# Attention by whole heads, dummy matmuls ahead of waits, and page loads from two queues

### What is the reference?

```python
h = rms_norm(x, norm1_w) * (1 + sc1) + sh1
proj = h @ w_in                                     # D_MODEL 1024
u_pool, q_a, k_a, v_a, q_d, k_d, v_d, z, b_raw, a_raw = jnp.split(proj, ...)
y_pool = pool_mixer(u_pool, ...)                    # trailing windows 2, 4, 8, 16
o_a = moba_attention(q_a, k_all, v_all, pos0)       # 8 heads of 64, key blocks of 256
o_d = gated_delta_rule(q_d, k_d, v_d, g, beta, S0)  # 4 heads of 64
...
x = x + g1 * (jnp.concatenate([y_pool, o_a, o_d], -1) @ w_out)
# then x + g2 * (silu(h2 @ w_gate) * (h2 @ w_up)) @ w_down
```

### What does the change do?

The list is reordered. S, T and O of the eight heads become one step H per head, in which TensorE issues the scores of the next head, a number of dummy matmuls on the identity, the transposes of this head and the output of the last one; VectorE normalises this head and masks the next. W0, A4, KNORM, BA, XD, MX and others stand at other places. Dummy matmuls (keep_awake) are put ahead of further waits. The second half of each load of value pages for sequences 5 to 7 is issued by ScalarE in place of SyncE.

```diff
-    ORDER = ("W1 W2 QS W7 K0 CEXT W8 K1 QSUM W9 K2 QNORM W10 BA CONV AB W3 DSUM K3 W4 DNORM KSUM K4 GN W5 K5 GC GBC "
-             "KNORM ROWS KK KR W6 K6 VR TI A4 W0 K7 KROW L1 K8 M1 VROW N1 L2 K9 M2 N2 K10 TAILS L3 S0 M3 N3 B4 T0 K11 "
-             "A5 L4 S1 M4 N4 B5 S2 L5 T1 O0 T2 A6 K12 S3 B6 M5 O1 S4 A7 T3 O2 K13 N5 S5 B7 T4 O3 A8 K14 L6 OQ M6 S6 "
-             "B8 UA T5 O4 A9 K15 B9 O5 POOL XB OWN S7 UB DMAX XC UC T6 T7 DEXP O6 O7 UD V0 V1 V2 V3 F0 V4 XD MX MW0 "
-             "V5 V6 MW1 V7 VE MD").split()
+    ORDER = ("W1 W2 QS W7 K0 CEXT W8 K1 QSUM W9 K2 QNORM W10 CONV BA AB W3 DSUM K3 W4 DNORM KSUM K4 GN W5 K5 GC KNORM "
+             "GBC KR ROWS KK W6 K6 TI VR L1 K7 KROW W0 K8 M1 VROW N1 L2 K9 M2 TAILS N2 A4 L3 S K10 M3 N3 B4 H0 A5 K11 "
+             "L4 M4 N4 B5 H1 A6 H2 L5 K12 M5 N5 B6 A7 H3 K13 OQ B7 H4 A8 L6 K14 M6 B8 H5 A9 UA K15 B9 H6 POOL OWN XB "
+             "UB DMAX UC XC H7 UD DEXP HE V0 XD V1 MX V2 V3 V4 F0 MW0 V5 V6 MW1 V7 VE MD").split()
+    FIRST_SPLIT = 5
...
             def pool_maps():
+                keep_awake(3, 8)
...
             def att_turn(h):
                 b = opened(f"PT{h}", h % 2)
+                for _ in range((14, 8, 2, 16, 4, 4, 18, 6)[h]):
+                    mm(b[:, 0:P], ident[:, :], ident[:, :])
                 pe.wait_ge(sem("probs"), h + 1)
...
+            def att_head(h):
+                if h + 1 < H:
+                    att_scores(h + 1)
+                att_turn(h)
+                if h >= 1:
+                    att_out(h - 1)
...
             def dn_turn(s):
+                if s:
+                    keep_awake(4, 8)
...
             def dn_carry():
+                keep_awake(6, 5)
...
             def own_scores():
                 pe.wait_ge(sem("own_diag"), 1)
+                keep_awake(6, 6)
...
             def page_weights():
+                keep_awake(5, 8)
...
             def page_values(q):
                 if q == 0:
+                    keep_awake(4, 9)
                     pe.wait_ge(sem("p_ready"), 1)
...
+            def att_head(h):            # VectorE
+                if h >= 1:
+                    full(v, f"PT{h - 1}")
+                att_norm(h)
+                if h + 1 < H:
+                    att_mask(h + 1)
+                if h >= 2 and h % 2 == 0:
+                    att_take(h // 2 - 1)
...
+            def att_head(h):            # ScalarE
+                att_pT(h)
+                if h + 1 < H:
+                    att_exp(h + 1)
+
+            def value_pages(q):
+                if q + 2 == FIRST_SPLIT:
+                    a.wait_ge(sem("table_in"), 16)
+                if FIRST_SPLIT <= q + 2 < NS:
+                    for hf in range(HALVES):
+                        item = ("v", (q + 2, hf))
+                        load_pages(a, item, range(PGI // 2, PGI))
...
-                    load_pages(sp, it, range(PGI))
+                    load_pages(sp, it, range(PGI // 2 if kind == "v" and i[0] >= FIRST_SPLIT else PGI))
```

More of the change, by code:

```diff
@@ L331, in _ @@
         def _(pe):
-            open_banks, opened_at = set(), [0] * 8
             def opened(name, b, readers=1):
@@ L337, in opened @@
                     pe.wait_ge(bank_free[b], frees[b])
-                open_banks.add(b)
-                opened_at[b] = len(filled)
                 fills[b] += 1
@@ L347, in closed @@
             def closed(ins, name):
-                open_banks.discard(filled[name][0])
                 ins.then_inc(bank_full[filled[name][0]], 1)
@@ L352, in mm @@
                 return pe.matmul(out, lhsT, rhs, start=start, stop=stop, skip_group_check=True)
-            def idle(n):
-                b = min((b for b in range(8) if b not in open_banks), key=lambda b: opened_at[b])
-                keep_awake(b, n)
             def keep_awake(b, n):
@@ L552, in att_scores @@
             def att_scores(h):
-                if h == 0:
-                    pe.wait_ge(sem("v_rows"), 2)
-                    pe.wait_ge(sem("k_done"), 1)
                 c, r = h // 2, 64 * (h % 2)
@@ L579, in att_out, with att_start @@
                     last.then_inc(sem("att_even"), 1)
+            def att_start():
+                pe.wait_ge(sem("v_rows"), 2)
+                pe.wait_ge(sem("k_done"), 1)
+                att_scores(0)
+            def att_head(h):
[4 more added lines that the diff above has]
+                    att_out(h - 1)
             def dn_heads():
@@ L814, in _ @@
                 "L": dn_inner, "M": dn_outer, "TAILS": lambda _: tails(), "POOL": lambda _: pool_maps(),
-                "S": att_scores, "T": att_turn, "O": att_out, "Z": idle,
+                "S": lambda _: att_start(), "H": att_head, "HE": lambda _: att_out(H - 1),
                 "UA": lambda _: dn_values(), "UB": lambda _: state("state1", 0, 5, "vn", 1),
@@ L1066, in att_mask @@
             def att_mask(h):
-                if h >= 2:
-                    full(v, f"PT{h - 2}")
                 b = full(v, f"S{h}")
@@ L1085, in att_take, with att_first @@
                 freed(v.tensor_copy(mixT[:, PCH + c, 0:T], b[:, 0:T]), f"O{c}")
-            def att_out(h):
-                if h % 2:
-                    att_take(h // 2)
+            def att_first(_):
+                att_mask(0)
+            def att_head(h):
[6 more added lines that the diff above has]
+                    att_take(h // 2 - 1)
             def cw(i, c):
@@ L1410, in _ @@
                 "DNORM": key_norm, "GN": dn_heads, "GC": dn_cumulate, "GBC": dn_spread, "ROWS": dn_rows, "KK": dn_products,
-                "M": outer, "S": att_mask, "T": att_norm, "O": att_out, "POOL": pool_maps,
+                "M": outer, "S": att_first, "H": att_head, "HE": lambda _: att_take(H // 2 - 1), "POOL": pool_maps,
                 "UA": dn_values, "UB": dn_state, "UC": dn_carry, "UD": dn_out, "XB": step_spread,
@@ L1708, in mix_high @@
                 inc(a.activation(a_hi[:, :, 0:T], mixT[:, :, 0:T], ACT.Copy), "mix_hi")
+            def att_head(h):
[9 more added lines that the diff above has]
+                        load_pages(a, item, range(PGI // 2, PGI))
             go = {
+                "V": value_pages,
                 "W": project, "QS": query_root, "QSUM": lambda _: head_root("qss", 0, 1.0 / HD, "rootq"),
@@ L1714, in _ @@
                 "GC": chunk_decays, "GBC": decay_matrices, "TI": dn_turn, "N": dn_turn, "L": dn_inner, "UA": dn_values,
-                "UD": out_squares, "XD": out_roots, "S": att_exp, "T": att_pT, "A": ada_rows,
+                "UD": out_squares, "XD": out_roots, "S": lambda _: att_exp(0), "H": att_head, "A": ada_rows,
                 "DMAX": page_exps, "MX": mix_high, "MD": mix_high_decoding, "MW": w_high,
```

### Where does the old version spend its time?

One profiled execution on the slowest core, in us unless ns is written; L12 is line 12 of the kernel. 1 busy time (PEld: TensorE's weight loads), 2 busy tenths in 40 slices (PEclk: granted clock), 3 DMA queues, 4 the chain that ended last, 5 costly groups with the idle time before them and its releaser, 6 DMA issues.

```text
span 567.4 us, 9715 instructions
## 1 busy us (share of the span) xinstructions
PE 507.3 (89%) x3667; PEld 420.6 (74%) x3667; DVE 330.4 (58%) x508; ACT 171.1 (30%) x250; POOL 83.3 (15%) x150
## 2 busy tenths in 40 slices
PE   6979999897899788688884499999999999999997
PEld 4558676575778665365730089799999999999996
DVE  2623288469769859787426345568466655645531
ACT  2300211722014433320205013364434434333430
POOL 6800000000123628353020000000000000000000
PEclk7869998999599988889696589999999999999999
DMA  9996385467128994977759895686655655465201
GB/s 291 332 305 225 98 282 181 138 157 264 35 81 268 330 363 154 350 223 224 224 142 346 288 312 178 213 271 222 199 173 167 205 170 184 131 203 166 70 12 38
DMA packets 98917, 116.49 MB, mean 205 GB/s; under 512 B 6302, under 2 KB 81263, under 8 KB 98855
## 3 DMA queue, kind: packets, MB, share of 16 engines
q1 hardware_dynamic: 96674, 110.71, 60.5%
q0 software_dynamic: 1744, 4.04, 2.7%
q10 hardware_dynamic: 452, 1.13, 0.6%
HBM read 113.04 MB, written 2.99 MB: 204 GB/s over the span
## 4 chain that ended last, share of the span: by engine, by line
PE 72%; DVE 10%; DMA 7%; SPq 4%; issue 3%; ACT 3%; ACTq 1%; POOL 1%; DVEq 0%
PE bank L352 67%; DMA ring<-in_ada_w_dram 4%; SPq L267 2%; SPq L262 2%; DVE prod L935 2%; DMA vql<-q_rows_dram 1%; DVE cv L1138 1%; DVE s_all L1055 1%; DMA ring<-in_cache_v_dram 1%; PE bank L408 1%; PE bank L565 1%; DVE mats L935 1%; DVE smpT L935 1%; PE bank L394 1%; DVE cv L1140 0%
## 5 line engine op out<-in xcount | busy, mean ns | idle before, releaser
L352 PE MATMUL bank<-a_hi,w_part 128*128 128x264 f32 x832 | 152.1, 284 | 0.7 <-DVE a_lo L1452 0.7
L352 PEld LDWEIGHTS bank<-a_hi,w_part 128*128 128x128 f32 x832 | 128.7, 188 | 1.0 <-issue 0.9
L935 DVE TENSOR_TENSOR w_part<-ring,w_part 128x2048 fp32r<-128x2048 f32 (+1 forms) x36 | 80.3, 2233 | 78.1 <-ACT w_part L1703 78.1
L352 PE MATMUL bank<-a_lo,w_part 128*128 128x264 f32 x416 | 117.9, 283 | 0.0
L1703 ACT ACTIVATE w_part<-ring 128x2048 fp32r<-128x2048 f32 (+1 forms) x36 | 67.1, 1868 | 78.6 <-PE bank L352 76.9
L352 PE MATMUL bank<-hT,ring 128*128 128x264 f32 x352 | 85.0, 401 | 1.7 <-ACT proj L1543 1.7
L352 PEld LDWEIGHTS bank<-hT,ring 128*128 128x128 f32 x352 | 68.3, 197 | 16.6 <-issue 4.6
L352 PEld LDWEIGHTS bank<-a_lo,w_part 128*128 128x128 f32 x416 | 78.4, 189 | 0.1
L352 PE MATMUL bank<-hid_hi,w_part 128*128 128x264 f32 x352 | 64.9, 285 | 0.0
L352 PEld LDWEIGHTS bank<-hid_hi,w_part 128*128 128x128 f32 x352 | 54.5, 188 | 0.1
L352 PE MATMUL bank<-hid_lo,w_part 128*128 128x264 f32 x176 | 49.7, 282 | 0.0
(11 more groups left out here) (353 smaller groups left out, 607.9 us busy)
## 6 DMA issues: line engine op xcount, KB each, us to landing
ring<-in_ada_w_dram SPq DMA_DIRECT2D x24, 1024.0 KB, 10.2
ring<-in_cache_k_dram SPq DMA_DIRECT2D x64, 256.0 KB, 3.8
ring<-in_cache_v_dram SPq DMA_DIRECT2D x48, 256.0 KB, 3.5
ring<-in_w_in_dram SPq DMA_DIRECT2D x11, 1024.0 KB, 5.5
ring<-in_w_gate_dram SPq DMA_DIRECT2D x11, 1024.0 KB, 5.2
ring<-in_w_up_dram SPq DMA_DIRECT2D x11, 1024.0 KB, 5.1
ring<-in_w_down_dram SPq DMA_DIRECT2D x8, 1024.0 KB, 5.2
ring<-in_w_down_dram SPq DMA_DIRECT2D x4, 768.0 KB, 4.9
```

What stands on the lines that cost most here:

```text
L352: return pe.matmul(out, lhsT, rhs, start=start, stop=stop, skip_group_check=True)
L935: return v.tensor_tensor(out, a, b_, op)
```

### How fast was the old version?

| | before |
|---|---|
| median of 3 runs | 569.17 us (567.02 to 569.47) |
| profiled execution | 569.17 us, span 567.4 us |
| TensorE busy (PE) | 507.3 us (89%) |
| VectorE busy (DVE) | 330.4 us (58%) |
| ScalarE busy (ACT) | 171.1 us (30%) |
| moved by DMA | 116.49 MB, 205 GB/s on average |
| mean granted TensorE clock | 0.916 of full |

### What did the forecast say?

The prediction saw TensorE and VectorE alternating small steps to about 290 us, then transfer-bound page values, then full TensorE; 569 + 17 (unhidden dummies) - 7 (clock) - 3 (split loads) = 576 us, range 566 to 588.

### Did it help?

Slower: a run takes 2.6% more time than it did.

The changed kernel takes 582.67 us (median of 4 runs, 581.69 to 584.72) against 568.6 us of the kernel before in the same comparison: ratio 1.0263, 95% interval 1.0218 to 1.0308, so 14 us slower. The profiled execution took 583.75 us (span 582.0 us). TensorE is busy for 532.5 us where it was 507.3, and VectorE for 328.0 us where it was 330.4.

A forecast was written before the change was run, and what follows sets the result against it.

The forecast's parts named there:

- The head-wise order is worth about nothing either way: Attention: going head by head, with the next head's scores and mask issued ahead, was put at about no gain or loss.
- 37 us of dummies, about 20 hidden, 7 given back by the clock: 10 us: Ahead of the page values: 156 dummy matmuls, partly hidden in TensorE's waits, start the page values about 10 us later.
- The split loads give 3 us: Last page loads: issuing from two queues gains only 3 us, as two stretches already ran full at 333 to 341 GB/s.
- Whatever moves the start of the output projection moves the end: After the page values: TensorE is full to the end, so a shift of the projection's start shifts the kernel's end.

### Why the direction was right and the size and the reason were wrong

The forecast was 576 us with a range of 566 to 588, slower with a chance of 0.68; measured were 582.67 us. The direction held and the range held the time. The loss was 14 us where 7 were forecast, and it came from a term that the forecast had set to nothing. That both came out right was luck: the two terms that the forecast did count, dummies and split loads, came to a gain together. In the new order the kernel took 582.67 us with both and 584.53 us with neither.

**The main cause.** It is the sequence of the steps between the pooling maps and the cached value pages: XB (the one-token update of the delta rule is spread and summed) now stands behind OWN (the gates of the pages), XC (its products) behind UC (the carried state), and UD (the output of the delta rule) ahead of DEXP (the weights of the pages). With this stretch alone in its new sequence, and no dummies and no split loads, the kernel took 580.49 us against 569.4 us, and the changed kernel with this stretch put back took 575.69 us against 582.67 us. The sequence of this stretch is thus worth 11.1 us by itself and 7.0 us within the whole change. Before, the update came first, and its products ran on TensorE while VectorE and ScalarE worked out gates and exponentials for the pages. In the new sequence the gates come first on both engines. With the stretch alone in the new sequence, TensorE waits 1.53 us for a copy that VectorE makes behind the gates and the update, and 0.65 us for the next result of VectorE; then it runs the products alone while VectorE stands idle for 8.77 us. The same work that had overlapped now stands in a row. The weights of the pages, moved behind the output of the delta rule, add another wait of 1.80 us. Of the 10.6 us that TensorE needs more for the stretch in that trace, waits are 4.4 us, and 5.3 us are the products (8.6 us in place of 4.9), the spread and some transposes taking longer: the products ran at a granted clock of 0.50 where it had been 1.00.

**"The head-wise order is worth about nothing either way".** This step failed. The forecast looked at the attention steps only and did not follow the other steps that moved in the same list. The new order with neither dummies nor split loads took 584.53 us against 568.77 us: 15.8 us. If the stretch above is worth 11.1 us in it as by itself, 4.7 us are left. They seem to lie ahead of the pooling maps, which start 6.4 us late in that kernel (268.34 against 261.91 us). The longest wait there, 6.38 us, is that of head 6 for its probabilities, whose normalisation VectorE has queued behind an item of key scores. That part was not tried by itself and stays an inference from one trace.

**"37 us of dummies, about 20 hidden, 7 given back by the clock: 10 us".** The mechanism held, the size was too large. There are 148 calls and not 156 (40 and not 48 of them in the delta-rule turns), and they added 39.9 us of busy time (62.1 against 22.2 us of identity matmuls). Alone, in the old order, they cost 574.61 less 568.77, or 5.8 us, with the first page value 4.8 us late; in the new order they cost 4.3 us (588.82 against 584.53 us, both with all loads from SyncE). With the split loads in place the new order with and without them took 582.67 and 581.31 us, 1.4 us apart, with runs that overlap. That the longer waits of the new order hide more of them is likely but not shown. The clock did rise as forecast: the granted clock from 200 to 250 us is 1.00 in the changed kernel and 0.86 before, and with the dummies alone the pooling maps even started 1.4 us early (260.52 against 261.91 us). The cost arises behind them, where the kernel before waited for only 1.75 us and 12.9 us of dummies were put in: 1.5 us of waiting was filled, and the full clock gave about 5 us back.

**"The split loads give 3 us".** Right in sign, too small here. With the split taken out the changed kernel took 588.82 us in place of 582.67, so it gives 6.1 us, and 4.9 us in the trace from the first page value to the output projection (49.2 against 44.3 us). With the dummies out as well it was worth 3.2 us in the medians (584.53 against 581.31 us), with runs that overlap. The transfers were not full on average as I had taken them to be: with one queue issuing they moved 304 GB/s over the last 25 us, with two 364 over the last 20. The Trainium skill, in "DMA: Bandwidth & Descriptors", section "Issuing engines are not separate DMA queues", says that starting transfers from several engines only saves the sequencer's time to start them. The trace agrees: alone, SyncE spent 22.3 us on the issues of the last 24 loads, and 13.7 us on the twelve that were left to it. That the whole gain comes from there was not tried apart.

**"Whatever moves the start of the output projection moves the end".** This held: it started 14.6 us later (350.05 against 335.46 us), and the spans differ by 14.6 us (582.0 and 567.4).

One part after the other, from the kernel before to the changed one: 15.8 for the order, plus 4.3 for the dummies, less 6.1 for the split, is 14.0 us. These are differences between neighbouring kernels, so they must add up, and another sequence of steps gives other shares, as the 5.8 and 1.4 us of the dummies show. The forecast had 0, plus 10, less 3.

**The clock.** In the changed kernel TensorE waited 1.77 us, up to 279.81 us, for the copy behind gates and update. The work behind that wait began at a granted clock of 1.00; by 280.40 us it was 0.50, the 1.2 GHz level, a second wait of 0.64 us followed, and the clock was still 0.50 from 281 to 290 us. The products took 1.02 us a group there. With the stretch put back TensorE waited no longer than 0.25 us between the pooling maps and the page values, the clock stayed at 1.00, the 2.4 GHz level, and the same groups took 0.63 us. "TensorE: Matmul & The Clock Gate" of the Trainium skill, section "HAM oscillation — how this bites in real kernels", tells of work behind a wait starting at the lower clock. The trace agrees in part: here the first 0.4 us of that work still ran at 1.00, and a longer wait of the same kernel, 3.04 us up to 199.84 us, was not followed by a fall at all. So two waits of 2.4 us in sum stood beside 3.7 us of slower products (8.6 against 4.9 us), and the length of a wait alone did not tell whether the clock would fall.

### What carries over to other kernels?

When a list of steps sets the order of several in-order engines, read for every moved step which engine waits for it and what the others can do meanwhile; three steps moved by one to three places cost 11 us here, and 148 dummy calls at most 6. The dummies held the granted clock at 1.00 from 225 to 250 us, where the new order alone had 0.80, but not behind the wait of 1.77 us. And they don't mend a sequence in which two engines take turns, and they cost time where they outlast the wait. Judge each part of a bundled change alone: the split loads gained 6 us and hid part of a loss of 20.

### What did the runs show of the hardware that was not expected?

Dummies that added 39.9 us of busy time moved the end by only 1 to 6 us. These are all dummies of the kernel before and of the changed one; the difference is 296 instructions, two for each of the 148 calls:

```profile
L352 PE MATMUL bank<-ident 128*128 128x128 f32 x140 | 22.2, 318 | 2.2 <-POOLq L1781 1.9 <-DVE modT L972 0.3
L347 PE MATMUL bank<-ident 128*128 128x128 f32 x436 | 62.1, 300 | 3.0 <-POOLq L1812 1.9 <-DVE pdT L1293 0.8 <-DVE modT L981 0.3
```

Issuing the last page loads from two queues raised the moved rate from 304 GB/s (over the last 25 us) to 364 (over the last 20), and the busy share of the DMA engines from 0.91 to 1.08. And the granted clock fell to half behind a wait of 1.77 us, but not behind one of 3.04 us in the same kernel. Its rows, with TensorE's busy time first and the granted clock third from the end:

```profile
196.80:199.84 3.04, 0.00 (x1) 0.01 (x1) 2.89 (x2) 0.00 (x0) 0.00 (x0) 1.00 1.08 359
...
279.80:280.20 0.40, 0.39 (x7) 0.40 (x8) 0.00 (x0) 0.00 (x0) 0.00 (x0) 1.00 1.04 307
280.40:281.20 0.80, 0.16 (x4) 0.04 (x2) 0.48 (x2) 0.00 (x0) 0.00 (x0) 0.50 1.06 356
```
